# Expert weights of a mixture-of-experts layer loaded as two parts of 12 KB per partition instead of three parts of 8 KB

## The diff under test

The matrices of an expert now stand in HBM as one row of 24 KB per partition: gate and up of step 0, of step 1, and so on to step 7, then down. They are loaded by two DMAs of 1536 KB, 12 KB per partition: the first holds steps 0 to 5, the second steps 6 and 7 and down. TensorE waits for the first before step 0 and for the second before step 6 (there is no separate wait at down), gives the first part back after step 5 and the second after down, and runs `beside` after step 5 instead of after step 3. The host only lays the arrays out differently.

```diff
--- before.py
+++ after.py
@@ -60,8 +60,8 @@
 GROUPS = STATIC // GP
 KEEP, HEADS = 18944, 6208
 EXPERT_W = 3 * DK * FF
-HALF_W = DK * FF
-KH = DK // 2
+KA = 6
+PART_W = EXPERT_W // 2
 PAIR_W = 2 * EXPERT_W
 SHAPES = {"even": (2, 2), "full": (3, 1), "three": (2, 1, 1)}
 SHAPE_OF = (["even"] * 2 + ["three"] * 4 + ["full"] + ["three"] * 2 + ["even"] + ["three"] * 2 + ["full", "three", "full"]
@@ -337,7 +337,7 @@
             sc_ps smax p_sb p_norm pT_ps pT_sb pv_ps attg_ready asq_sb
             y_ps yg yT_ps yT_sb glu_ps glu_sig ssmg_ready ssm_ready ssq_sb xr_done mix_a mix_ps
             x1_ready x_hi_ready x_lo_ready chosen
-            up_half up down loop_up loop_down placed
+            up_most up down loop_up loop_down placed
             gates_ready perm_ready sorted_ps sorted_sb ids_ready x1T_ps x1T_sb router_ps sig_sb rank_ps rt_ps rt_sb tab_ps
             tables sh_up sh_silu sh_h sh_tps sh_tps_sb onehot gated gath xg_sb silu
             h_ready tps tps_sb combined down_left y_left sh_down y_hi y_lo ln_shift normed final0 final1 dve act
@@ -345,19 +345,18 @@
         S = {n: sem("s_" + n) for n in names.split()}
         up, down = S["up"], S["down"]
 
-        wgu_in = [[sem(f"s_wgu_in{s}_{h}") for h in range(2)] for s in range(RING)]
-        wd_in = [sem(f"s_wd_in{s}") for s in range(RING)]
-
-        def place_w(s, part):
+        w_in_part = [[sem(f"s_w_in{s}_{h}") for h in range(2)] for s in range(RING)]
+
+        def place_w(s, first, many):
 
             base, off = (ring, s * EXPERT_W) if s < FIXED else (keep, 6144)
-            return base[:, off + part * HALF_W:off + (part + 1) * HALF_W]
+            return base[:, off + first:off + first + many]
 
         def gate_up_w(s, k):
-            return place_w(s, k // KH).rearrange("p (n k f) -> p n k f", n=2, k=KH)[:, :, k % KH, :]
+            return place_w(s, k * 2 * FF, 2 * FF)
 
         def down_w(s, k):
-            return place_w(s, 2).rearrange("p (k n) -> p k n", k=FK)[:, k]
+            return place_w(s, 2 * DK * FF + k * D, D)
 
         block = ctx.enter_context(nc.Block())
 
@@ -387,24 +386,21 @@
             for h in range(2):
                 sp.dma_start(wo[:, 4 * h:4 * h + 4], w_o[:, 4 * h:4 * h + 4]).then_inc(S["ld_wo"], 16)
 
-            def load_gate_up(slot, expert, half):
-                sp.dma_start(place_w(slot, half), A["w_gate_up"][bass.ds(expert, 1), half].rearrange("a p w -> p (a w)")
-                             ).then_inc(wgu_in[slot][half], 16)
-
-            def load_down(slot, expert):
-                sp.dma_start(place_w(slot, 2), A["w_down"][bass.ds(expert, 1)].rearrange("a (p k) n -> p (a k n)", k=FK)
-                             ).then_inc(wd_in[slot], 16)
+            def load_part(slot, expert, part):
+
+                at = slice(part * PART_W, (part + 1) * PART_W)
+                sp.dma_start(place_w(slot, part * PART_W, PART_W),
+                             A["w_expert"][bass.ds(expert, 1), :, at].rearrange("a p w -> p (a w)")
+                             ).then_inc(w_in_part[slot][part], 16)
 
             def expert_at(col):
                 return sp.value_load(ids[0:1, bass.ds(col, 1)], min_val=0, max_val=E - 1)
 
 
             sp.wait_ge(S["y_ps"], 2)
-            for half in range(2):
+            for part in range(2):
                 for e in range(2):
-                    load_gate_up(e, e, half)
-            for e in range(2):
-                load_down(e, e)
+                    load_part(e, e, part)
 
             sp.wait_ge(S["pT_ps"], 3)
             for n in range(2):
@@ -421,43 +417,38 @@
             sp.dma_start(low8, A["low8"]).then_inc(S["ld_route"], 16)
 
             sp.wait_ge(S["mix_ps"], 4)
-            for half in range(2):
+            for part in range(2):
                 for e in range(2, FIXED):
-                    load_gate_up(e, e, half)
-            for e in range(2, FIXED):
-                load_down(e, e)
+                    load_part(e, e, part)
 
             sp.wait_ge(S["ids_ready"], 1)
             sp.wait_ge(S["sh_up"], 2)
             fifth = expert_at(FIXED)
-            for half in range(2):
-                load_gate_up(FIXED, fifth, half)
+            load_part(FIXED, fifth, 0)
             for i in range(STATIC):
                 nexts = [e + RING for e in UNITS[i] if e + RING < TURN]
                 if nexts:
                     experts = [expert_at(e) for e in nexts]
-                    for half in range(2):
-                        sp.wait_ge((S["up_half"], up)[half], i + 1)
-                        for e, expert in zip(nexts, experts):
-                            load_gate_up(e % RING, expert, half)
+                    sp.wait_ge(S["up_most"], i + 1)
+                    for e, expert in zip(nexts, experts):
+                        load_part(e % RING, expert, 0)
                     if i == 0:
                         sp.wait_ge(S["sh_down"], 1)
-                        load_down(FIXED, fifth)
+                        load_part(FIXED, fifth, 1)
                     sp.wait_ge(down, i + 1)
                     for e, expert in zip(nexts, experts):
-                        load_down(e % RING, expert)
+                        load_part(e % RING, expert, 1)
 
             sp.wait_ge(S["over_ready"], 2)
             over = sp.value_load(cnt[0:1, 0:1], min_val=1, max_val=XU // 2)
             with sp.Fori(0, over) as j:
                 experts = [expert_at(2 * j + (E + u)) for u in range(2)]
                 sp.wait_ge(S["loop_up"], j + 1)
-                for half in range(2):
-                    for u in range(2):
-                        load_gate_up((TURN + u) % RING, experts[u], half)
+                for u in range(2):
+                    load_part((TURN + u) % RING, experts[u], 0)
                 sp.wait_ge(S["loop_down"], j + 1)
                 for u in range(2):
-                    load_down((TURN + u) % RING, experts[u])
+                    load_part((TURN + u) % RING, experts[u], 1)
 
             sp.wait_ge(up, STATIC)
             for n in range(2):
@@ -1568,14 +1559,14 @@
                 early = isinstance(i, int) and i < FIXED // 2
                 for k in range(DK):
                     for q, (s, loads) in enumerate(slots):
-                        if k % KH == 0 and s not in [slot for slot, _ in slots[:q]]:
-                            pe.wait_ge(wgu_in[s][k // KH], 16 * loads)
+                        if k in (0, KA) and s not in [slot for slot, _ in slots[:q]]:
+                            pe.wait_ge(w_in_part[s][k // KA], 16 * loads)
                         last = mm(ps[tile(q), 6, :], tokens(k)[:, tile(q)], gate_up_w(s, k),
                                   start=(k == 0), stop=(k == DK - 1))
                         if k == 0 and q == 0 and isinstance(i, int) and i == STATIC - 1:
                             last.then_inc(S["loop_down"], 1)
-                    if k == KH - 1:
-                        last.then_inc(S["up_half"], 1)
+                    if k == KA - 1:
+                        last.then_inc(S["up_most"], 1)
                         if isinstance(i, int) and i == 0:
                             tables()
                             shared_turned()
@@ -1615,8 +1606,6 @@
                 for c in range(2):
                     for k in range(FK):
                         for q, (s, loads) in enumerate(slots):
-                            if c == 0 and k == 0 and s not in [slot for slot, _ in slots[:q]]:
-                                pe.wait_ge(wd_in[s], 16 * loads)
                             last = mm(ps[tile(q), 6 + c, :], hT[:, b, k * P + TILE * q:k * P + TILE * (q + 1)],
                                       down_w(s, k)[:, c * 512:(c + 1) * 512], start=(k == 0), stop=(k == FK - 1))
                     last.then_inc(S["down_left"] if c == 0 else down, 1)
@@ -1726,9 +1715,8 @@
         rest = w[:, list(ROPE_ORDER), cut:] if name == "w_uq" else w[:, :, cut:]
         arrays[name] = np.ascontiguousarray(np.concatenate([w[:, :, :cut].reshape(len(w), -1),
                                                             rest.reshape(len(w), -1)], 1))
-    arrays["w_down"] = np.ascontiguousarray(a["w_down"][0])
-    arrays["w_gate_up"] = np.ascontiguousarray(np.stack([a[n][0].reshape(E, P, 2, KH * FF).transpose(0, 2, 1, 3)
-                                                         for n in ("w_gate", "w_up")], 3)).reshape(E, 2, P, HALF_W)
+    gate_up = np.stack([a[n][0].reshape(E, P, DK, FF) for n in ("w_gate", "w_up")], 3).reshape(E, P, 2 * DK * FF)
+    arrays["w_expert"] = np.ascontiguousarray(np.concatenate([gate_up, a["w_down"][0].reshape(E, P, FK * D)], 2))
     step = np.broadcast_to(a["log_step"][0][None, :], (P, G))
     arrays["lam"] = np.ascontiguousarray(np.stack([twice(a["lambda_re"][0]), twice(a["lambda_im"][0]), step], 1))
     arrays["bstack"] = states(a["b_re"][0], a["b_im"][0])
```

## The program it belongs to

```python
D_MODEL, SEQ, N_EXPERTS, TOP_K, EXPERT_FF = 1024, 256, 64, 8, 256

def moe(x, w_router, router_bias, w_gate, w_up, w_down, ws_gate, ws_up, ws_down):
    ...                                   # scores, 4 of 8 groups, top 8 experts, gates (T, E)
    def expert_block(args):
        xb, gb = args
        h = jax.nn.silu(jnp.einsum('td,edf->tef', xb, w_gate)) * jnp.einsum('td,edf->tef', xb, w_up)
        return jnp.einsum('tef,efd->td', h * gb[..., None].astype(h.dtype), w_down)

    routed = lax.map(expert_block, (xt.reshape(-1, MOE_BLOCK, D),
                                    gates.reshape(-1, MOE_BLOCK, N_EXPERTS)))
    shared = (jax.nn.silu(xt @ ws_gate) * (xt @ ws_up)) @ ws_down
    return (routed.reshape(T, D) + shared).reshape(B, S, D)
```

## Where the time went without the edit

| what | value |
|---|---|
| time, median of 3 runs | 662.71 us (660.58 to 663.26) |
| time of the profiled execution | 664.17 us |
| its span | 662.3 us |
| TensorE matmuls busy | 558.5 us (84%) |
| VectorE / ScalarE busy | 229.6 us (35%) / 151.2 us (23%) |
| DMA queue of SyncE | 33744 packets, 221.64 MB, 81.6% of 16 engines' span |
| moved from 215 us to 612 us | 423 to 429 GB/s in each slice |
| TensorE idle for a load of gate and up, 210 us to 630 us | 24.3 us (7 waits) and 8.8 us (1 wait) |
| loads of 1024 KB of experts, issue to landing (median) | 18.9 to 20.5 us |

### Profiler output for the unedited kernel

One profiled execution on the slowest core, in us unless ns is written; L12 is line 12 of the kernel. 1 busy time (PEld: TensorE's weight loads), 2 busy tenths in 40 slices (PEclk: granted clock), 3 DMA queues, 4 the chain that ended last, 5 costly groups with the idle time before them and its releaser, 6 DMA issues.

```text
span 662.3 us, 9932 instructions
## 1 busy us (share of the span) xinstructions
PE 558.5 (84%) x4034; PEld 274.7 (41%) x4034; DVE 229.6 (35%) x426; ACT 151.2 (23%) x272; POOL 28.8 (4%) x39
## 2 busy tenths in 40 slices
PE   2999889999999988799599959999679959999980
PEld 0468477555544433244134314444224424443440
DVE  5995876458323220122202212222202221223335
ACT  5476574032211111111011101111101111111121
POOL 3000000000000000000000000000000000000004
PEclk9998999999999999999899969999979989999986
DMA  8500699335479999999999999999999999999901
GB/s 322 203 1 2 73 392 426 153 144 237 161 284 373 426 425 425 427 425 426 427 426 426 426 426 426 425 427 426 427 426 426 426 427 426 426 426 425 412 32 63
DMA packets 34542, 223.69 MB, mean 338 GB/s; under 512 B 4208, under 2 KB 4528, under 8 KB 9520
## 3 DMA queue, kind: packets, MB, share of 16 engines
q1 hardware_dynamic: 33744, 221.64, 81.6%
q10 hardware_dynamic: 752, 1.41, 0.7%
HBM read 220.81 MB, written 1.05 MB: 335 GB/s over the span
## 4 chain that ended last, share of the span: by engine, by line
PE 68%; DMA 18%; DVE 6%; ACT 4%; issue 2%; POOL 1%; ACTq 1%; POOLq 0%; SPq 0%; DVEq 0%
PE ps L1225 65%; DMA ring<-in_w_gate_up 14%; DMA keep<-in_w_gate_up 3%; ACT keep L539 2%; ACT heads L539 1%; DVE keep L1171 1%; DVE oneT L801 1%; DVE gslot L1175 1%; PE ps L1598 1%; DVE ring L805 1%; PE ps L1602 1%; DVE st L812 1%; PE ps L1284 1%; PE ps L1242 1%; DVE heads L805 1%
## 5 line engine op out<-in xcount | busy, mean ns | idle before, releaser
L1225 PE MATMUL ps<-ring,keep 128*32 128x512 f32 (+1 forms) x2132 | 316.9, 614 | 48.5 <-DMA ring<-in_w_gate_up 24.3
L1225 PEld LDWEIGHTS ps<-ring,keep 128*32 128x32 f32 (+1 forms) x2132 | 92.2, 116 | 201.5 <-issue 141.4
L1225 PE MATMUL ps<-keep 128*32 128x512 f32 (+3 forms) x624 | 161.3, 540 | 16.6 <-DMA keep<-in_w_gate_up 8.8
L539 ACT ACTIVATE keep<-ps 128x512 f32<-128x512 f32 (+2 forms) x102 | 50.8, 552 | 291.4 <-PE ps L1225 278.1
L805 DVE TENSOR_TENSOR keep<-keep,ps 128x256 f32<-128x256 f32 x28 | 11.7, 421 | 204.1 <-ACT keep L539 203.2
L1225 PEld LDWEIGHTS ps<-keep 128*32 128x32 f32 (+1 forms) x624 | 46.8, 126 | 58.7 <-issue 39.9
L539 ACT ACTIVATE ext<-ps,gslot 128x512 f32<-128x512 f32 x50 | 34.4, 687 | 141.3 <-PE ps L1225 141.3
L1225 PE MATMUL ps<-split 128*128 128x512 f32 (+1 forms) x256 | 59.3, 377 | 0.0
L1180 DVE CAST split<-ext 128x1024 fp32r<-128x1024 f32 x25 | 17.4, 694 | 116.7 <-ACT ext L539 116.7
L1225 PE MATMUL ps<-split,oneT 128*128 128x512 f32 x200 | 52.9, 407 | 0.9 <-DVE split L805 0.9
L1225 PEld LDWEIGHTS ps<-split 128*128 128x128 f32 x256 | 42.0, 190 | 26.9 <-issue 19.7
(11 more groups left out here) (172 smaller groups left out, 349.4 us busy)
## 6 DMA issues: line engine op xcount, KB each, us to landing
ring<-in_w_gate_up SPq DMA_DIRECT2D x104, 1024.0 KB, 20.2
ring<-in_w_down SPq DMA_DIRECT2D x52, 1024.0 KB, 18.9
keep<-in_w_gate_up SPq DMA_DIRECT2D x24, 1024.0 KB, 20.5
keep<-in_w_down SPq DMA_DIRECT2D x12, 1024.0 KB, 20.2
ring<-in_w_o SPq DMA_DIRECT2D x2, 2048.0 KB, 12.9
ring<-in_w_in SPq DMA_DIRECT2D x2, 1856.0 KB, 15.3
keep<-in_x SPq DMA_DIRECT2D x2, 512.0 KB, 6.6
ring<-in_w_glu SPq DMA_DIRECT2D x1, 1024.0 KB, 17.7
```

Source lines behind the costliest of these rows:

```text
L539: return nc.scalar.activation(out_, in_, func, **k)
L1225: return nc.tensor.matmul(o, l, r, start=start, stop=stop, **k)
```

## Timing with the edit

The edit cost 0.81% of the run time.

Timed side by side, five runs each, the changed kernel took 667.64 us (665.97 to 668.74) and the kernel before 661.56 us (660.58 to 663.26). The ratio is 1.0081, 95% interval 1.006 to 1.0103. The profiled execution took 668.74 us, span 666.8 us.

A forecast was written before the change was run, and what follows sets the result against it. The prediction took the weight stream, about 426 GB/s, to set the pace up to TensorE's last wait in unit 19. 662.7 us plus 5.3 (2.5 of lag, 2.8 of coarser parts) gave 668.0 us, range 662.5 to 672.0.

The forecast's parts named there:

- The stream sets the pace, and the end moves with the last wait: From 215 to 612 us weights stream at about 426 GB/s; TensorE's last wait, unit 19 until 543.6 us, sets the end.
- Unit 19 loses 2.8 us by the coarser parts: In unit 19, TensorE waits at step 6 for the third expert's second part, landing at 558.4 us; cost 2.8 us.
- The stream runs 2.5 us later, by the 1024 KB issued less during the ramp: Before the stream is full, 1024 KB less is issued and cannot be caught up: 2.5 us lag from there on.
- the stretch is full from 215 us on: Weight stream from 215 us to 612 us: moves about 426 GB/s without a gap, 1024 KB per 2.46 us.
- the way to the other side: Full stream up to unit 19: 12 KB rows 2% faster over 345 us return 7 us, ending at 661; faster 0.11.
- The later releases are hidden by a queue 20 us deep: Behind unit 19's wait: units of two experts leave TensorE the slower side, and the 20 us queue hides later releases.

## Afterwards

### Why the prediction was right, and where one of its terms was short

**The main cause.** The change made the kernel 0.81% slower (667.64 against 661.56 us) because weights that come and go in parts of 12 KB per partition start the stream later (the side work of unit 0, which moved with them, adds to it) and let TensorE use what has landed later, at the two places where nothing makes that good: the ramp, while the ring of slots fills, and unit 19, the last unit that waits for weights. In the first 100 us of the stream the DMA engines moved 294 GB/s instead of 312, worth 4.2 us, of which the faster full stream returned 2.1 us; unit 19 added 2.7 us. With eight of the 64 experts (4 to 8 and 52 to 54) back in three loads of 8 KB, and the side work of units 0 and 19 back after step 3, the ratio to the kernel before fell from 1.0081 to 1.0002 (0.9986 to 1.0019), with the other 56 experts still in parts of 12 KB. The loads of these eight, their waits and their give-backs were put back together; the shares of the three are argued from the traces and not shown one by one.

**The forecast** was 668.0 us, 5.3 us over the 662.7 us then known; measured were 667.6 us, 6.1 us over the 661.6 us of the runs beside it.

**"The stream sets the pace, and the end moves with the last wait."** This held for the changed kernel. Its DMA engines moved 429 GB/s from 240 to 540 us, TensorE waited for weights for the last time in unit 19, until 560.0 us, and the units behind it never did. Moving that point moved the time, but not by the full amount: with only experts 52 to 54 in three loads of 8 KB again and the side work of unit 19 after step 3, the transposes of unit 19 came 3.1 us sooner after the first load's issue, and the ratio fell from 1.0081 to 1.0044. TensorE then met the next wait for weights, in unit 21, until 587.0 us, and 1.9 of the 3.1 us came back by the last unit.

**"Unit 19 loses 2.8 us by the coarser parts."** The mechanism came as forecast. TensorE was to start near 547.3 us and wait again at step 6 until 558.4 us; the trace shows 549.0 and 560.0 us. Its first issue of an expert load is itself 2.0 us later than in the trace of the kernel before, and counted from there both waits end within 0.4 us of the forecast. Three loads of 8 KB let step 0 begin when 1024 KB of that expert had landed, and hid the landing of the next load behind four steps and the side work. Twelve kilobytes make step 0 wait for 1536 KB, and steps 6 and 7 for a part that is sent only behind the first parts of the two other experts of its group. The whole loss up to the transposes of unit 19 was 4.9 us, 2.2 of them lag of the stream (below), which leaves 2.7 us for this term.

**"The stream runs 2.5 us later, by the 1024 KB issued less during the ramp."** This is the step that was short: it had one of the terms, and the net came out near only since others offset each other, which is luck. Taking one transfer off the end of the last wait at step 0, the group's transfers began at 543.59 - 2.46 = 541.1 us before, 399.3 us behind the first issue, and at 549.01 - 3.67 = 545.3 us in the changed kernel, 401.5 us behind it. That is 2.2 us of net lag. These windows show it from the side of the DMA engines, for the first 100 us behind the first issue and the 295 us after them (GB/s at the end), of the kernel before and then of the changed one:

```profile
141.82:241.82 100.00, 95.99 (x606) 48.48 (x604) 40.98 (x131) 24.97 (x39) 3.65 (x6) 1.00 0.78 312
241.82:536.82 295.00, 246.78 (x1775) 103.78 (x1778) 55.97 (x95) 41.78 (x76) 9.21 (x15) 0.95 1.01 426
```

```profile
143.82:243.82 100.00, 92.78 (x588) 46.45 (x590) 39.34 (x126) 23.61 (x36) 3.04 (x5) 1.00 0.74 294
243.82:538.82 295.00, 251.83 (x1762) 108.79 (x1762) 56.33 (x95) 42.43 (x78) 9.22 (x15) 0.95 1.01 429
```

The ramp cost (312 - 294) / 426 x 100 = 4.2 us, not 2.5, and the full stream returned 3 / 426 x 295 = 2.1 us, not nothing. The forecast left out three things:

- The side work of unit 0 moved with the split of the steps, and VectorE's split of the one-hot matrix is ready only after it. TensorE idled 1.25 us there, once, and the second part of the next experts was given back that much later. With both groups of experts in three loads of 8 KB, putting that side work back after step 3 made the wait vanish, the transposes of unit 19 came 1.2 us sooner, and the first 100 us moved 310 instead of 304 GB/s, worth 1.4 us.
- The queue ran thin a second time, near 216 us: 366 GB/s from 215 to 223 us where it had been 424, worth (424 - 366) x 8 / 426 = 1.1 us. Taken alone this counts too much, since just before, from 60 to 65 us behind the first issue, the changed kernel moved 420 GB/s and the kernel before 365, 0.6 us the other way. The forecast had said that the stretch is full from 215 us on, which was true of the trace before and not of the one after.
- Against these, the full stream was faster: 429 against 426 GB/s. The forecast named that as the way to the other side, with 2% and 7 us; it was 0.7% and 2.1 us.

With experts 4 to 8 alone in three loads of 8 KB the first 100 us moved 303 GB/s, so this returns 2.1 of the 4.2 us. The end gained less clearly: the transposes of unit 19 came 1.4 us sooner, the median was 1.8 us lower (665.80 against 667.64 us), and the ratio fell by 0.0042, some 2.8 us.

**The rate.** It comes with the size of the packets or of the loads, not with the layout: all experts from the same rows of 24 KB, but in loads of 8 KB per partition, were back at 426 GB/s. These runs do not tell the size of the packets from that of the loads. The Trainium skill, DMA: Bandwidth & Descriptors, section "Why small descriptors are slow (HBM only)", names a fixed overhead of about three cycles per packet beside 32 bytes per cycle; an estimate from it is 3 cycles on 256 for 8 KB and on 384 for 12 KB, a gain of 0.4%. The traces agree in direction and order of size, with 0.7%.

**"The later releases are hidden by a queue 20 us deep."** In the steady part they were: the rate never fell there, and issue to landing was still 17.2 and 18.4 us in the median, after 18.9 to 20.5 us before. In the ramp, where the queue is empty, they were not.

### What to carry to other kernels

In this kernel the ring of buffers, fed by a saturated queue, was all but indifferent to how finely it is given back, except where the queue is not full yet and at the last point where the consumer waits; read the grain of the first loads and of the last binding ones from the trace, and choose it there, not for all loads alike. Then look behind the last wait again: once it comes sooner, the next one can bind. Larger loads raise the rate only a little when it is near its limit (here 0.7% for half as much again), and the first piece of work then waits for more bytes. Work that rides on a step number moves when the step number does: look at what other engines make from it.

### What the runs showed of the hardware

- Loads of 12 KB per partition are not cut into smaller packets: the queue's packets fell from 33744 to 24528. Of these 9216, 64 x 128 = 8192 are data packets of the 64 loads that went, and 64 x 16 = 1024 packets of under 512 bytes. The counts of the small ones are, from the profile of the kernel before and then of the changed kernel:

```profile
DMA packets 34542, 223.69 MB, mean 338 GB/s; under 512 B 4208, under 2 KB 4528, under 8 KB 9520
```

```profile
DMA packets 25325, 223.68 MB, mean 335 GB/s; under 512 B 3184, under 2 KB 3504, under 8 KB 8496
```

  Each load brings 16 small packets beside its 128 rows. The Trainium skill, DMA: Bandwidth & Descriptors, section "Why a DMA increments its semaphore by 16 and not by 1", says that each of the 16 DMA engines posts its own increment behind its data; the counts agree.
- The profiled executions of the two kernels, whose instructions up to 100 us are the same, differed by 1.7 us in one group of 32 matmuls, where the granted clock was 1.00 in one and 0.65 in the other (in the mean of 100 to 104 us, so between the levels of 1.2 and 2.4 GHz), and by 1.6 us the other way in the last unit (0.79 against 1.00). Differences of half a per cent between single traces are therefore read between two events behind such a place, not from the spans.
